# A twelve-stage transformer kernel on one core: masks, memory scaling and the order of VectorE's work in the attention stages

**Trace summary.** How to read it: one execution, slowest core, us unless ns; L and a number is a source line. 1 busy time by engine, 2 the same in 40 slices (tenths; PEclk the granted TensorE clock), 3 DMA queues, 4 the chain that set the end, 5 groups by cost and what they waited for, 6 DMA issues and landing times.

```text
span 2517.1 us, 40767 instructions
## 1 busy us (share of the span) xinstructions
PE 2338.5 (93%) x17728; PEld 2210.3 (88%) x17728; DVE 1520.2 (60%) x2165; ACT 1091.6 (43%) x1291; POOL 259.8 (10%) x220
## 2 busy tenths in 40 slices
PE   7888899998699999999989899999999989889997
PEld 6767799996578999999978788999999978788997
DVE  4665588745556887656555546566666545546664
ACT  4335444533445445334335445334334335445332
POOL 1710000010000000000526110000000015210000
PEclk9889999998799999999989899999999999999999
DMA  8543255542134555455623343555555633344542
GB/s 245 155 129 116 85 170 182 186 151 67 46 122 153 195 174 182 170 185 168 194 84 114 105 160 125 184 185 170 183 170 182 171 106 103 99 151 137 183 169 82
DMA packets 314229, 373.78 MB, mean 148 GB/s; under 512 B 23071, under 2 KB 280883, under 8 KB 312899
## 3 DMA queue, kind: packets, MB, share of 16 engines
q1 hardware_dynamic: 309011, 353.31, 43.0%
q0 software_dynamic: 3424, 11.50, 1.6%
q10 hardware_dynamic: 1616, 6.37, 0.7%
HBM read 361.97 MB, written 9.18 MB: 147 GB/s over the span
## 4 chain that ended last, share of the span: by engine, by line
PE 80%; DVE 11%; ACT 6%; issue 2%; DMA 0%; DVEq 0%; ACTq 0%
PE banks L798 21%; PE banks L799 21%; PE banks L801 21%; DVE wlo L1640 3%; PE banks L828 3%; PE banks L829 3%; ACT whi L1249 2%; PE banks L832 2%; PE banks L808 2%; PE banks L1075 1%; PE banks L1037 1%; PE banks L969 1%; PE banks L956 1%; ACT x_hi L1295 1%; PE banks L1061 1%
## 5 line engine op out<-in xcount | busy, mean ns | idle before, releaser
L798 PE MATMUL banks<-x_hi,wlo 128*128 128x256 f32 (+1 forms) x4344 | 1114.1, 289 | 21.6 <-DVE wlo L1640 8.3
L799 PE MATMUL banks<-x_lo,whi 128*128 128x256 f32 (+1 forms) x4344 | 1104.2, 286 | 0.0
L1249 ACT ACTIVATE whi<-raw 128x2048 fp32r<-128x2048 f32 (+2 forms) x340 | 637.9, 1878 | 650.2 <-PE banks L801 594.8
L798 PEld LDWEIGHTS banks<-x_hi,wlo 128*128 128x128 f32 (+1 forms) x4344 | 848.4, 195 | 40.4 <-issue 26.6
L799 PEld LDWEIGHTS banks<-x_lo,whi 128*128 128x128 f32 (+1 forms) x4344 | 849.4, 196 | 0.0
L1640 DVE TENSOR_TENSOR wlo<-raw,whi 128x2048 fp32r<-128x2048 f32 (+3 forms) x307 | 698.1, 2284 | 228.3 <-ACT whi L1249 228.1
L801 PE MATMUL banks<-x_hi,whi 128*128 128x256 f32 x4344 | 692.8, 285 | 0.0
L801 PEld LDWEIGHTS banks<-x_hi,whi 128*128 128x128 f32 x4344 | 600.6, 194 | 3.8 <-issue 1.3
L766 POOL TENSOR_TENSOR wlo<-raw,whi 128x512 fp32r<-128x512 f32 x124 | 160.2, 1323 | 1302.9 <-ACT whi L1249 1302.9
L828 PE MATMUL banks<-x_hi,wlo 128*128 128x256 f32 (+1 forms) x632 | 180.8, 316 | 37.7 <-DVE xT L1669 20.1
L828 PEld LDWEIGHTS banks<-x_hi,wlo 128*128 128x128 f32 (+1 forms) x632 | 129.1, 204 | 46.0 <-issue 17.8
(11 more groups left out here) (239 smaller groups left out, 2061.2 us busy)
## 6 DMA issues: line engine op xcount, KB each, us to landing
raw<-in_ffn_w_gu SPq DMA_DIRECT2D x88, 1024.0 KB, 5.1
raw<-in_ffn_w_down SPq DMA_DIRECT2D x66, 1024.0 KB, 5.2
raw<-in_ffn_w_up SPq DMA_DIRECT2D x44, 1024.0 KB, 5.2
raw<-in_w_in SPq DMA_DIRECT2D x42, 1024.0 KB, 5.3
raw<-in_ca_w_kv SPq DMA_DIRECT2D x16, 1024.0 KB, 5.2
raw<-in_od_w_in SPq DMA_DIRECT2D x12, 1024.0 KB, 5.1
raw<-in_ev_w_in SPq DMA_DIRECT2D x10, 1024.0 KB, 6.2
raw<-in_w_in SPq DMA_DIRECT2D x20, 512.0 KB, 5.2
```

Source lines behind the costliest of these rows:

```text
L798: eng.matmul(out, a[1], b[0], start=first and i == 0, stop=False, skip_group_check=True)
L799: eng.matmul(out, a[0], b[1], start=False, stop=False, skip_group_check=True)
L1249: eng.activation(whi[s % SETS][:, 0:ch["n"]], raw[i % SLOTS][:, 0:ch["n"]], ACT.Copy).then_inc(S["weights_hi"], 1)
```

**Timings so far.**

- time, median of 3: 2518.95 us (2516.1 to 2519.39)
- time of the profiled execution: 2518.95 us
- its span: 2517.1 us
- granted TensorE clock, mean: 0.958
- PE busy: 2338.5 us (93%)
- DVE busy: 1520.2 us (60%)
- ACT busy: 1091.6 us (43%)
- POOL busy: 259.8 us (10%)
- chain that ended last: PE 80%, DVE 11%, ACT 6%, issue 2%

**Task.**

```python
def stick_breaking_attention(q, k, v):          # one block of 128 queries; 5 heads of 64
    z = einsum('bqhd,bkhd->bhqk', qb, k) * d ** -0.5
    strict = key_pos[None, :] < qpos[:, None]
    log_beta = jax.nn.log_sigmoid(z)
    log_1m_beta = jnp.where(strict, jax.nn.log_sigmoid(-z), 0.0)
    after = lax.cumsum(log_1m_beta, axis=3, reverse=True) - log_1m_beta
    a = jnp.where(strict, jnp.exp(log_beta + after), 0.0)
    return einsum('bhqk,bkhd->bqhd', a, v)

# the memory, normed once for each of the four cross-attentions:
x = x + memory_cross_attention(rms_norm(x, norm_cross[l]), rms_norm(mem, norm_mem[l]), ...)
x = x + memory_cross_attention_2(rms_norm_2(x, ca_norm[l]), rms_norm_2(mem, mem_norm[l]), ...)
# the two "dual" attentions: mLSTM (two directions) and
# differential attention, softmax(q1 k1) - lam * softmax(q2 k2), four heads each
```

**Patch.** Four things are done.

- Memory scaling: GpSimd's sixteen products by the gain and two by the norm become sixteen fused products on VectorE. For the first block they stand at the end of the first `heads` stage, for the second between the units of the first hybrid layer's linear stage. GpSimd keeps the stores; the second pair of stores is placed after the odd mixer's chunks in its program.
- Stick-breaking mask: TensorE no longer adds the mask to the scores on a diagonal block; VectorE multiplies by the strict mask ahead of the running sum and adds the negative mask behind it. ScalarE's exponential of slot i moves from slot i+1 to the end of slot i.
- In VectorE's loop of softmax and stick stages, `empty` moves behind the maxima (or behind the stick chain).
- In VectorE's loop of dual stages, `prob(i - 1)` stands ahead of `front(i)`.

```diff
             heads_norm([(0, 2, g), (2, 2, g), (4, 2, g + 1)], HD, "rows_even", "axial",
                        dict(cell=True, n=number("gates"), width=16, bias=gate_bias[:, 0:16]),
-                       fill={"pre": (M[1], M[0]), 0: (M[2], M[1]), 1: (M[3], M[2])})
+                       fill={"pre": (M[1], M[0]), 0: (M[2], M[1]), 1: (M[3], M[2])}, mem_scale=0)
...
             def spill(which):
 
-                eng.wait_ge(S["mem_scale"], which + 1)
                 for i in range(2):
-                    done = (2 * which + i) * (KT + 1)
-                    for k in range(KT):
-                        gain = prow[("norm_mem", "mem_norm_2")[which]] + KT * i + k
-                        eng.tensor_scalar(mem_out[i][:, k, :], mem_x[:, k, :], cols[:, gain:gain + 1], None, ALU.mult).then_inc(S["mem_scaled"], 1)
-                    eng.wait_ge(S["mem_scaled"], done + KT)
-                    eng.tensor_tensor(mem_out[i], mem_out[i], mem_rs.unsqueeze(1).to_broadcast([P, KT, SEQ]), ALU.mult).then_inc(S["mem_scaled"], 1)
-                    eng.wait_ge(S["mem_scaled"], done + KT + 1)
+                    eng.wait_ge(S["mem_scaled"], 2 * which + i + 1)
                     eng.dma_start(mem_in[2 * which + i].ap(), mem_out[i].rearrange("p k c -> p (k c)")).then_inc(S["mem_stored"], 16)
...
             for i, c in enumerate(chunks):
-                if i == first_of_hybrid:
+                if i == last_of_odd:
                     spill(1)
...
                         for j, h in enumerate(un["heads"]):
-                            m = eng.matmul(sc[:, j0 + j, at:at + n], h["q"][:, t * P:(t + 1) * P], h["k"][:, 0:n], start=True, stop=h["row"] is None and not stick)
+                            m = eng.matmul(sc[:, j0 + j, at:at + n], h["q"][:, t * P:(t + 1) * P], h["k"][:, 0:n], start=True, stop=h["row"] is None)
...
-                            elif stick:
-                                m = eng.matmul(sc[:, j0 + j, at + t * P:at + n], ident_r[:, :], later[:, :], start=False, stop=True)
...
                     if i < len(units):
                         (logs if stick else exps)(i)
-                    if stick and 0 <= i - 1 < len(units):
-                        stick_probs(i - 1)
                     fill(st, i)
+                    if stick and i < len(units):
+                        stick_probs(i)
...
+            def mem_scaled(which, first, end):
+
+                for at in range(first, end):
+                    i, k = divmod(at, KT)
+                    gain = prow[("norm_mem", "mem_norm_2")[which]] + KT * i + k
+                    m = eng.scalar_tensor_tensor(out=mem_out[i][:, k, :], in0=mem_x[:, k, :], scalar=cols[:, gain:gain + 1], in1=mem_rs,
+                                                 op0=ALU.mult, op1=ALU.mult)
+                    if k == KT - 1:
+                        m.then_inc(S["mem_scaled"], 1)
...
                     if mem and i == mem["at"][1] + 1:
                         mem_roots(mem["which"])
+                    if mem and i > mem["at"][1] + 1:
+                        k = 2 * (i - mem["at"][1] - 2)
+                        mem_scaled(mem["which"], min(16, k), min(16, k + 2))
+                if mem and len(units) > mem["at"][1] + 1:
+                    mem_scaled(mem["which"], min(16, 2 * (len(units) - mem["at"][1] - 2)), 16)
...
                 if st["gates"]:
                     row_parts(st["gates"])
+                if st.get("mem_scale") is not None:
+                    mem_scaled(st["mem_scale"], 0, 16)
...
                     step(eng.scalar_tensor_tensor(out=soft, in0=z, scalar=0.0, in1=tmp, op0=ALU.max, op1=ALU.add))
+                    hold()
+                    step(eng.tensor_tensor(soft, soft, every[0], ALU.mult))
...
-                    eng.tensor_tensor(z, z, tmp, ALU.subtract).then_inc(S["att_max"], 1)
+                    step(eng.tensor_tensor(z, z, tmp, ALU.subtract))
+                    hold()
+                    eng.tensor_tensor(z, z, every[1], ALU.add).then_inc(S["att_max"], 1)
...
                 for i in range(len(units) + 2):
-                    empty(st, i)
                     if i < len(units):
                         if st["att"] == "stick":
                             sticks(i)
                         else:
                             maxima(i)
-                            normalise(i)
+                    empty(st, i)
+                    if i < len(units) and st["att"] != "stick":
+                        normalise(i)
                     fill(st, i)
...
                 for i in range(len(units) + lag + 1):
                     fill(st, i)
+                    if 1 <= i <= len(units):
+                        prob(i - 1)
                     if i < len(units):
                         front(i)
-                    if 1 <= i <= len(units):
-                        prob(i - 1)
```

More of the change, by code:

```diff
@@ L191, in build @@
         pick = sb("pick", [P, 8], F32R)
-        later, ident_r = (sb(n, [P, P], F32R) for n in ("later_keys", "ident_parts"))
         bcol = sb("bcol", [P, 2, QT, 4])
@@ L619, in build @@
             before = (even_mixer if l % 2 == 0 else odd_mixer)(now, nm)
+            last_of_odd = len(chunks)
             nm, now = fold(prow["norm_ffn"] + 8 * l, 1 - b), nm
@@ L628, in build @@
             nm, now = fold(prow["ca_norm_2"] + 8 * l, 1 - b), nm
-            first_of_hybrid = len(chunks) if l == 0 else first_of_hybrid
             before = hybrid_mixer(now, nm, l)
@@ L1619, in enter @@
                     eng.wait_ge(S["more_consts_loaded"], 16)
-                    eng.tensor_copy(later[:, :], C("strict_neg", 0, P))
             subtracted = [0]
@@ L1721, in start @@
                 eng.tensor_copy(rr[:, :], C("zero").to_broadcast([P, 512]))
-                eng.tensor_copy(ident_r[:, :], ident)
                 for p0 in range(0, P, 32):
@@ L1943, in sticks @@
                     tmp, soft = stick_tmp[b][:, 0:m, :], stick_soft[b][:, 0:m, :]
+                    every = [C(n).unsqueeze(1).to_broadcast([P, m, TRI]) for n in ("strict", "strict_neg")]
                     eng.wait_ge(S["att_exp"], u + 1)
                     step(eng.scalar_tensor_tensor(out=soft, in0=z, scalar=0.0, in1=tmp, op0=ALU.max, op1=ALU.add))
+                    hold()
+                    step(eng.tensor_tensor(soft, soft, every[0], ALU.mult))
                     hold()
```

**Predicted.** TensorE, busy 93% of the span, was taken to bound the kernel, with little filling in the stick stage. 32 - 1 + 4 + 1 - 3 = 33 us over 2519 gave 2552 us, between 2535 and 2566, slower 0.93.

**Effect.** The edit cost 1.8% of the run time.

The changed kernel takes 2564.36 us in the median (2563.58 to 2566.03) against 2519.17 us: a ratio of 1.018, 95% interval 1.0163 to 1.0198, or 45 us more. The profiled execution has a span of 2564.0 us, 46.9 more than before.

The account below looks back on a forecast made before the run.

Parts of the forecast that it names:

- The stick stages: Stick-breaking stage, once per hybrid layer: freeing behind the chain plus two mask passes costs 16 us a layer, 32 for two.
- the second merge unit: Slot 1 of the stick stage: it waits for a bank freed near 1411.3 instead of about 1402.
- The mask: Stick stage: two added VectorE passes, each 0.96 us for two heads; ten small TensorE mask matmuls go, giving back 1 us.
- The top-k stages: Top-k stage of each of two layers: the same order costs about 2 us a layer, 4 us.
- The dual stages: Two dual stages: VectorE and ScalarE run in series where they overlapped, third scores start earlier; 0 to 2 us, 1 taken.
- the earlier third scores: Two dual stages: the new order starts the third scores 2 us earlier, set against VectorE and ScalarE in series.
- The memory scaling: Scaling leaves GpSimd: about 8 us of stalls and 2 of low clock go, 7 come back; net -3 us.
- 8 us of stalls: While GpSimd scaled, a split took 6.29 us against a mean of 2.3, a multiply 5.02 against 0.68; about 8 us go.
- 2 us of clock: Behind the VectorE stalls of the memory scaling: 2 us of TensorE's low clock go.
- 7 us at the barrier: Sixteen fused products, 0.48 us each less overlap, stand in front of the softmax stage's barrier: 7 us back.
- The cost in the hybrid layer: Memory scaling products in the hybrid layer: TensorE hardly waits there, so no cost was counted.

**Why the prediction was right in its direction, and too low.**

The prediction was 2552 us, between 2535 and 2566, and slower; the kernel took 2564.36. The main cause of the outcome is the order of VectorE's work: it takes linear units out of their PSUM banks behind the stick-breaking chain instead of ahead of it. Put alone into the kernel before, that order made it 31 us slower (ratio 1.0127, 1.0107 to 1.0148); undone alone in the changed kernel, it gave 26 of the 45 us back. TensorE starts unit u only when unit u-2 has left its bank, and in a stick stage its waits for banks grew to 2.9, 4.5 and 10.2 us, where before there was one of 1.9.

The time lies inside the stated range, under 2 us below its upper end, and the steps are not all right. Each loss was taken too small (the two stick stages by 7 us, the top-k stages by 3.5, the dual stages by 6), and the 3 us gained by the memory scaling are not shown. That the time stayed inside is in part luck: in the neighbourhood stage, which the prediction did not name, the new order of VectorE's work gave 3 us back. The kernels with the new order ran through that stage 1.3 to 3 us faster than the kernel before, and those with the old order no faster.

**The stick stages: right in the mechanism, 3 to 4 us a layer too small.** The prediction walked through the slots of the stage: the second merge unit (a short linear unit that projects an earlier attention's output, placed here as filling) waits for a bank freed behind the chain, the scores behind it are late, so the next chain is late, so the units of the next slot start 16 us late, 32 us for two layers. Measured, those units start 18 us late, and the stage takes 19 to 20 us longer, 39 us for two. The walk held for the second merge unit, which came when forecast, counted from the stage's start. (Its bank had been free before the change from 1400.1 us, not from about 1402, which alters nothing in the sum, as TensorE came to it only at 1403.9.) It missed the first merge unit's 2.9 us wait, which comes from the one-head chain of slot 0: beside GpSimd's weight splits (1399.5 to 1404.0 us) its scans took 2.06 us instead of 1.01 and the subtraction and second mask pass 1.4 and 1.5 us, and the bank came free behind them. And it gave the start of the units and left the speed behind it as it was: TensorE was busy for 49.2 us where it had been for 45.0 and 46.0, at a granted clock of 0.71 instead of 0.87 and 0.90. In the worst stretch, 1420 to 1430 us, it was at 0.50, the lower of the two levels (1.2 GHz), where it stood still for most of the time (its wait of 10.2 us ends at 1432.9). The Trainium skill, page "TensorE: Matmul & The Clock Gate", section "What's actually happening", says that the gate sets the clock by how busy the array has been. The trace agrees in this stretch: TensorE was busy for 2.7 of the 10 us at 0.50, and for 8.2 of 10 at 0.86 in the kernel before. A busy share alone does not tell the clock, though: with only the order of VectorE's work undone, one wait of 7.2 us was followed by windows in which TensorE was busy for 9.1 of 10 us at 0.50.

**The mask.** The two mask passes on VectorE were priced in the chain at 0.96 us each for two heads, and they took 0.96. Their whole worth is 5 to 6 us with the new order (ratio 1.0161 with the mask back on TensorE against 1.018) and 7 us with the old one (1.0054 against 1.0083); the intervals overlap in both pairs, and the traces put it at 7 and 13 us. They are dear for a reason that the prediction only half had: taking the mask matmuls off TensorE, reckoned as 1 us gained, gained nothing in a place where TensorE waits for VectorE. With the mask on VectorE and the old order, TensorE arrived 3.7 us sooner, 2.4 of them by the missing mask matmuls, at a bank that came free 1.5 us later, and waited 7.2 us instead of 1.9.

**The top-k stages.** Forecast at 4 us for two layers, because there too VectorE takes the linear units out behind its own work on the scores, they took 7: the gap between the two kernels grows by 3.4 to 4.1 us in each, and by nothing once the old order is back.

**The dual stages: this step failed.** The prediction saw that VectorE and ScalarE come to run in series, set the earlier third scores against it, and took 1 us. With the old order of the dual stages back in the changed kernel 6 us return (ratio 1.0163 against 1.018, with overlapping intervals); by the traces the mLSTM stage costs 5 us and the difference stage 2, and with that order back neither costs more than 0.2. The walk had left out what ScalarE's program holds behind its exponentials: the copy of the transposes of two units earlier. VectorE's probabilities of unit 2 now stand ahead of the maxima of unit 3, ScalarE's exponentials of unit 3 start after 8.4 us of idling, the copy of unit 1 comes behind them, and TensorE's transposes of the unit after it wait 8.8 us for it; with the old order they do not wait, and the following ones wait 2.4 us for VectorE. The third scores did start earlier, by 2.5 us where the prediction had said 2, but the stage as a whole lost.

**The memory scaling.** Forecast at -3 us: 8 us of stalls gone and 2 us of clock, against 7 us at the barrier. With this part of the change alone, the products moved from GpSimd to VectorE, the kernel had a ratio of 0.9992 (0.9977 to 1.0008), so -3 us is neither shown nor excluded. The terms can be read singly. The VectorE split that had been stalled fell from 6.29 to 2.29 us and the multiply from 5.02 to 0.69. The rows for the second half of the gates were ready 6.8 us sooner, counted from 54 us into the execution, where the changed kernel led by 3.6 us before any memory product had been made. The sixteen products took 6.42 us, and the wait at the barrier rose from 1.5 to 8.0 us. That leaves 0.3 us; the 2 us of clock did not come, the granted clock of the 31 us ahead of the end of that wait being 0.82 before and after. In the other profiled kernels with the memory scaling moved, the stretch from 54 to 153 us came out 0.5 to 3.8 us shorter, so the profiled executions do not settle the 3 us either. The cost in the hybrid layer was nothing, as forecast. The stalls themselves were VectorE standing still until one GpSimd instruction had ended: a split that started 0.45 us after a GpSimd product of 4.59 us ended 2.15 us behind it. The Trainium skill, page "SBUF — State Buffer", section "Who interferes with whom", says that a VectorE instruction with two inputs in SBUF and a GpSimd instruction that reads SBUF exclude each other, and whichever starts first holds the ports to its end. The trace agrees in the 4.59 us case, and in the other direction: a split that started at 81.22 took its usual 2.28 us, and the GpSimd product that started 0.09 us behind it took 2.98 us, where most of its kind took 0.92.

**What stays open.** With mask and order both undone the changed kernel is still 12 us slower by the medians (ratio 1.0054, 1.0038 to 1.0071), of which 7 are the dual stages by the trace. Of the rest, the trace shows 4.3 us in the first stick stage, where TensorE's waits are those of before but its clock is 0.50 in a stretch that had 0.86, and none in the second. ScalarE's exponentials, moved from the next slot to the end of their own, are the only change left there. They were not undone by themselves, so that they cost these microseconds is not shown, and one comparison speaks against it: two kernels with the new order that differ in the stick stages only by these exponentials lose 15.4 and 16.8 us there with them early, and 15.8 and 17.0 with them late. That this stretch fell to the lower clock in one execution by chance is not excluded.

**What to carry to other kernels.**

In a loop in which one engine both frees another's buffers and waits for that engine's results, free first: a freeing of 0.7 us put behind a chain of 3.9 us cost 16 to 17 us a stage here (in the profiled execution of the kernel with the order alone), since the chain's own input was made late by the buffer that it held back. To price a change of order, walk every engine's program through the slots, with what stands behind the moved work on the third engine too (here a copy behind exponentials); and where the walk finds new idle time on TensorE, add busy time at the lower clock to it, here a fifth to a quarter as much again. Moving work off an engine that waits gives nothing, however small the work's price on the other engine looks.

**What the runs showed of the hardware.**

- A GpSimd product over 128x2048 with two inputs in SBUF stopped VectorE instructions with two inputs in SBUF until its end: 6.29 us for a split of 2.29 us and 5.02 us for a multiply of 0.69 us.
- Unit by unit the stick stage at half clock is slow beyond its waits: two merge units, 36 matmuls together, took 10.3 us (1432.89 to 1443.21) against 5.9 us for two at full clock in the kernel before (1401.0 to 1406.9).
- A busy TensorE can stay at the lower clock: in the changed kernel with only the order of VectorE's work undone TensorE is busy for 9.1 of 10 us in both windows from 1420 to 1440 us and at 0.50, and it does less in them (34 and 42 matmuls) than the kernel before in 8.2 and 9.5 us (54 and 54).
